# A decoder layer on eight cores: queries normed with tokens over the partitions, context quarters and the last pieces handled in another order

## The chip, the cores and the metric

One Trainium2 chip, all 8 cores, the same program on each with its own inputs; the cores don't talk to each other. The metric is the device time of one execution, in microseconds, of the slowest core.

## What is computed

One decoder layer over 256 tokens of width 2048, all in float32. A normed copy of x goes through one large input projection into three mixers: a gated causal convolution, attention with a forget gate (8 heads of 128, here "fox") and attention over 256 memory tokens (4 heads of 256, here "mem"). Queries and keys of both attentions are normed per head. The three outputs are projected, gated and summed, projected again and added to x; a squared-ReLU MLP of width 8192 follows.

```python
h = _rms(x, norm1_g);  proj = h @ w_in          # conv b, c, v | fox q, k, v, f | mem q | 3 gates
y_conv = conv_bg * _causal_dwconv(conv_cg * conv_v, conv_w);  o_conv = y_conv @ w_conv_out
fq = _rms(fq.reshape(b, s, 8, 128), fox_q_g);  fk = _rms(fk.reshape(b, s, 8, 128), fox_k_g)
o_fox = _forgetting_attention(fq, fk, fv, log_sigmoid(f_logit + b_f)) @ w_fox_out
kv = _rms(mem, mem_norm_g) @ w_mem_kv           # keys and values of the memory
o_mem = softmax(_rms(qm) @ _rms(km).T / 16) @ vm @ w_mem_out
x = x + (g0 * o_conv + g1 * o_fox + g2 * o_mem) @ w_out
x = x + square(relu(_rms(x, norm2_g) @ w_up)) @ w_down
```

`_rms` divides by the root of the mean square over the last axis (plus 1e-6) and multiplies by a gain.

## The kernel before

**Tiling.** A core owns 64 tokens (four groups) and one half of the 2048 output columns. Keys and values are needed for all 256 tokens, so each core makes them whole, from `ctx_parts` (the context: mem first, then x). Every matmul is made in split precision: a float32 weight is the sum of `whi` (rounded) and `wlo` (the rest), and so is the left operand.

**The weight stream.** All weights of a core lie in memory in the order of use, as 256 pieces ("slots", N = 256) of 1 MB: 128 partitions by four blocks of 512 columns. SyncE issues them in order (L386 to L397) into `raw`, a ring of 6 pieces; it may load piece n when TensorE has used piece n - 6. ScalarE rounds each piece into `whi` in two halves (`split_hi`, L426), VectorE subtracts to get `wlo` (`split_lo`, L669; it writes into the memory of `raw`), TensorE multiplies (`products`, L1028 to L1065). "Heavy" pieces (keys and values, 256 tokens) need 24 matmuls, the first two kinds (cc, cv) 12, the others 8. Pieces named in FINE are loaded, rounded and subtracted in quarters of 512 columns (L397, L422, L664): before, the first piece and the last six.

**Order.** Each engine runs one list over the slots: at slot n it first does its part of piece n and then whatever is due at n, in program order. When something is due is fixed by lists: EVAC_AT, TURN_AT, TAKE_AT for a block of 512 columns that is finished, CTX_AT for the context quarters, NORM_AT for the queries, UNIT_AT for the attention units. A finished block is evacuated from PSUM by ScalarE (L464, L475) into one of three `stage` buffers, for the folded ones summed by VectorE (L837), turned by TensorE so that channels lie over the partitions (`turn`, L1084 to L1090), and taken from PSUM by ScalarE or VectorE (`take`). A stage buffer is free once block g - 3 is turned.

**Queries before.** Blocks mq0, mq1, fq0, fq1 are turned first. At slots 44, 52, 85, 97 ScalarE squares and copies them (`norm_take`, L512, L513: 128 x 256), TensorE sums the squares over the partitions with a matrix of ones (`norm_sums`, L1127), VectorE makes the variance (L714), ScalarE its root (L518), and VectorE a reciprocal, a Newton step and the products over 128 x 256 or 128 x 128 elements (`norm_scale`, L725 to L737) in the following slots. Keys are normed before they are turned: tokens lie over the partitions, and the factors are a few columns (L744 to L758, L523), applied by ScalarE in place (L534).

**Context.** Four quarters of mem and four of x. At slot CTX_AT ScalarE squares a quarter (L542) and rounds it (L552), at the next slot VectorE adds up the squares (L698, L699), at the second one it makes the low part (L707), which TensorE's heavy pieces and SyncE's next quarter but one (L380) wait for. SyncE issues in program order, so a wait at L380 holds the pieces behind it. At slots 14 and 68 TensorE adds four partial sums with `ones` (L1105, sixteen records each).

**End.** The last block (down, 1) is evacuated, turned, added to `x2` (L828) and stored in one DMA of 128 KB (L408).

Of the kernel before, what the change touches and what calls it, by code (L numbers as in the profile page):

```python
# [22 lines left out]
P = 128  # L23
# [61 lines left out]
FINE = [0] + list(range(N - 6, N))  # L85
# [23 lines left out]
NORMS = [g for g, (b, _) in enumerate(GROUPS) if ORDER[b][0] in ("mq", "fq")]  # L109
KEYS = [b for b in range(B) if ORDER[b][0] in ("mk", "fk")]  # L110
ACT_TAKES = ("cc", "cb", "gate", "mk", "mq", "fk", "fq")
# [22 lines left out]
NORM_AT, EVAC_AT, TURN_AT, TAKE_AT = [], [], [], []  # L134
# [4 lines left out]
for g, (b, t) in enumerate(GROUPS):  # L139
    kind = ORDER[b][0]  # L140
    evac = END[b] + EVAC_LATER.get(ORDER[b], 3)
    if kind in ("mk", "fk"):
        evac = max(evac, (MEM_SUM if kind == "mk" else X_SUM) + 5)
    if g >= STAGES:
        evac = max(evac, TURN_AT[g - STAGES] + 2)
    turn = max(evac + (5 if b in KEYS else 1 if (b, t) in FD else 0), TAKE_AT[g - 2] if g >= 2 else 0, TURN_AT[-1] if g else 0)
    take = turn + TAKE_LATER.get(ORDER[b], 3)
    if g in NORMS:
        take = max(take, NORM_AT[-1] + 8 if NORM_AT else 0, F_SLOT + 12 if kind == "fq" else 0)
        NORM_AT.append(take)  # L150
    EVAC_AT.append(evac)
    TURN_AT.append(turn)
    TAKE_AT.append(take)
# [20 lines left out]
for u in range(UNITS):  # L174
    k, q, v, _ = unit_blocks(u)
    at = max(TAKE_AT[GR[k, 1]], NORM_AT[NORMS.index(GR[q, 0])] + 6, EVACUATED_AT[EV[v, 1]] - 9,
# [5 lines left out]
    if u == 3:  # L182
        at = max(at, NORM_AT[-1] + 2)
# [7 lines left out]
assert all(at + 2 < X_SUM or at > F_SLOT + 11 for at in NORM_AT)  # L191
# [14 lines left out]
B_HI, B_LO, B_SLOT = T, T + 32, 19  # L206

# [7 lines left out]
def build(nc, t_in, out):  # L215
    ctx = ExitStack()
    with ctx:
# [53 lines left out]
        norm_raw, norm_sq = sb("norm_raw", [P, CHUNKS * T]), sb("norm_sq", [P, CHUNKS * T])  # L271
        norm_var, norm_inv = sb("norm_var", [P, CHUNKS * T]), sb("norm_inv", [P, CHUNKS * T])
# [15 lines left out]
        sm = sb("sm", [P, 160])  # L288
# [8 lines left out]
        key_ss, key_var, key_root, key_inv, key_tmp, key_scale = (small(2 * CHUNKS) for _ in range(6))  # L297
        q_gain = small(3)
# [24 lines left out]
        def attn_bank(u):  # L323
# [6 lines left out]
        evacuated, folded, turned = sem("evacuated"), sem("folded"), sem("turned")  # L330
        act_took, dve_took = sem("act_took"), sem("dve_took")
# [10 lines left out]
        squared, norm_summed, norm_var_ready, norm_root, normed = (  # L342
            sem("squared"), sem("norm_summed"), sem("norm_var_ready"), sem("norm_root"), sem("normed"))
# [13 lines left out]
        def norm_width(i):  # L357

            return CHUNKS * T // (2 if ORDER[GROUPS[NORMS[i]][0]][0] == "mq" else 1)

        def key_heads(b):
            return CHUNKS // (2 if ORDER[b][0] == "mk" else 1)
# [11 lines left out]
        def _(sp):  # L374
            def load_context(j):
                which, q = divmod(j, QUARTERS)
                src = (mem_dram, x_dram)[which].rearrange("p (k m) -> p k m", k=KT)
                if j >= 2:

                    sp.wait_ge(ctx_ready, j - 1)  # L380
                sp.dma_start(ctx_raw[:, j % 2], src[:, PK * q:PK * (q + 1), :]).then_inc(ctx_landed[j % 2], 16)
# [22 lines left out]
            for j in range(OUT_COLS // COLS):  # L404

                sp.wait_ge(out_ready, j + 1)
                s = slice(CHUNKS * T * j, CHUNKS * T * (j + 1))
                sp.dma_start(out[:, s], out_sb[:].rearrange("p c m -> p (c m)")[:, s]).then_inc(stored, 16)  # L408
            sp.wait_ge(stored, 16 * (OUT_COLS // COLS))

        @block.scalar
        def _(act):
# [19 lines left out]
            def evacuate(i):  # L432
# [33 lines left out]
                if b in KEYS:  # L466
# [7 lines left out]
                    act.activation(key_sq[:, t, :], acc(b, t), ACT.Square, scale=scale).then_inc(key_squared, 1)  # L474
                act.activation(dst, acc(b, t)[0:rows, :], ACT.Copy, scale=scale).then_inc(evacuated, 1)  # L475

            def take(g):
# [4 lines left out]
                if b in KEYS:  # L482
# [10 lines left out]
                    return  # L493
                if kind == "cc":
# [11 lines left out]
            def norm_take(i):  # L506
                g = NORMS[i]
                act.wait_ge(turned, g + 1)
                if i:

                    act.wait_ge(normed, i)
# [801 lines left out]
```

## Time and profile before

| | us |
|---|---|
| median of 3 runs | 868.1 (862.85 to 874.14) |
| the profiled execution | 853.77 |
| its span on the slowest core (core 1) | 852.2 |
| spans of the eight cores | 844.1 to 852.2 |
| PE, DVE, ACT busy | 737.7, 719.9, 635.0 |

The profile is of the slowest core of one execution. Its time is its span and 1.6 us around it. The three other runs took 9 to 20 us more than the profiled one. Busy PE time counts pipelined matmuls whose records overlap. A line L... is a line of the kernel before.

### The profile page before, as it was taken

Reading aid. Unit: us, or ns where it says so; the run is one execution under the profiler, and the core shown is the slowest. Engines: PE = TensorE matmul, PEld = TensorE weight load, DVE = VectorE, ACT = ScalarE, POOL = GpSimd, SP = SyncE. Lnnn points to the kernel's source line nnn. Section 1 sums busy time; section 2 is a strip of 40 time slices with the busy share of each in tenths; the row PEclk is TensorE's granted clock in tenths of the full one; section 3 lists DMA queues with packets and bytes.
Section 4 is the critical chain, followed back from the end, with each engine's and each line's share of the span. In section 5 each row is a group of like instructions: output and inputs, shape, how many; then the busy total and the mean of one; then the engine's idle time right before and its main releaser. Section 6 shows DMA issues by size and latency. Waiting matters only on the chain.

```text
span 852.2 us, 11733 instructions; the slowest of 8 cores (844.1 to 852.2 us)
## 1 busy us (share of the span) xinstructions
PE 737.7 (87%) x3188; PEld 536.6 (63%) x3188; DVE 719.9 (84%) x853; ACT 635.0 (75%) x783; POOL 0.2 (0%) x4
## 2 busy tenths in 40 slices
PE   3799999999989999999998778878787787776787
PEld 2467686777768877877776655656555455454444
DVE  4878878899989599898878899899888888887786
ACT  3866777879988598898687776667677777766675
POOL 0000000000000000000000000000000000000000
PEclk9899999999999999999999899979999999999998
DMA  8999999999999899999999999999999999999995
GB/s 242 323 319 298 333 332 328 315 311 332 307 328 312 275 321 327 324 338 328 324 327 341 341 338 320 341 326 329 335 344 344 330 330 342 345 336 326 346 334 195
DMA packets 41903, 274.60 MB, mean 322 GB/s; under 512 B 4656, under 2 KB 5232, under 8 KB 9968
## 3 DMA queue, kind: packets, MB, share of 16 engines
q1 hardware_dynamic: 41840, 273.86, 97.1%
q8 instruction: 28, 0.46, 0.2%
q14 instruction: 35, 0.29, 0.1%
HBM read 273.57 MB, written 0.26 MB: 321 GB/s over the span
## 4 chain that ended last, share of the span: by engine, by line
DMA 37%; PE 36%; DVE 14%; issue 6%; ACT 5%; SPq 1%; DVEq 0%; ACTq 0%
DMA raw<-in_w 37%; PE bank L1064 9%; DVE wlo L669 9%; PE bank L1065 8%; PE bank L1028 5%; PE bank L1030 5%; PE bank L1029 5%; ACT whi L426 4%; DVE wlo L664 1%; PE bank L1090 1%; DVE parts L707 1%; PE bank L1035 1%; PE bank L1037 1%; PE bank L1036 1%; PE bank L1088 0%
## 5 line engine op out<-in xcount | busy, mean ns | idle before, releaser
L669 DVE TENSOR_TENSOR wlo<-raw,whi 128x1024 fp32r<-128x1024 f32 x498 | 583.9, 1220 | 87.3 <-ACT whi L426 83.6
L426 ACT ACTIVATE whi<-raw 128x1024 fp32r<-128x1024 f32 x498 | 498.1, 1052 | 177.0 <-DMA raw<-in_w 176.2
L1064 PE MATMUL bank<-whi,h_parts 128*128 128x512 f32 x256 | 111.6, 436 | 38.5 <-DVE wlo L669 38.1
L1064 PE MATMUL bank<-whi,own_parts 128*128 128x512 f32 x288 | 116.9, 406 | 3.7 <-DVE wlo L669 3.4
L1065 PE MATMUL bank<-wlo,own_parts 128*128 128x512 f32 x288 | 113.5, 394 | 0.0
L1028 PE MATMUL bank<-whi,parts 128*128 128x512 f32 x256 | 102.6, 401 | 10.1 <-DVE wlo L669 7.7
L1065 PE MATMUL bank<-wlo,h_parts 128*128 128x512 f32 x256 | 103.0, 402 | 0.0
L1030 PE MATMUL bank<-wlo,parts 128*128 128x512 f32 x256 | 100.4, 392 | 0.0
L1029 PE MATMUL bank<-whi,parts 128*128 128x512 f32 x256 | 100.4, 392 | 0.0
L1064 PEld LDWEIGHTS bank<-whi,h_parts 128*128 128x128 f32 x256 | 49.4, 193 | 80.8 <-issue 73.9
L1064 PE MATMUL bank<-whi,parts 128*128 128x512 f32 x128 | 56.3, 440 | 23.0 <-DVE wlo L669 20.4
L1064 PEld LDWEIGHTS bank<-whi,own_parts 128*128 128x128 f32 x288 | 54.0, 188 | 22.2 <-issue 10.9
L1028 PEld LDWEIGHTS bank<-whi,parts 128*128 128x128 f32 x256 | 48.4, 189 | 25.1 <-issue 14.9
L1065 PEld LDWEIGHTS bank<-wlo,own_parts 128*128 128x128 f32 x288 | 54.2, 188 | 11.0
L1064 PEld LDWEIGHTS bank<-whi,parts 128*128 128x128 f32 x128 | 24.4, 191 | 49.3 <-issue 46.5
L1030 PEld LDWEIGHTS bank<-wlo,parts 128*128 128x128 f32 x256 | 48.4, 189 | 10.5
L1029 PEld LDWEIGHTS bank<-whi,parts 128*128 128x128 f32 x256 | 48.5, 190 | 9.4
L1065 PEld LDWEIGHTS bank<-wlo,h_parts 128*128 128x128 f32 x256 | 49.8, 194 | 6.6
L1065 PE MATMUL bank<-wlo,parts 128*128 128x512 f32 x128 | 51.3, 400 | 0.0
L1035 PE MATMUL bank<-whi,own_lo 128*66 128x512 f32 x64 | 27.3, 427 | 15.9 <-DVE wlo L664 11.4
L1064 PE MATMUL bank<-whi,merged_parts 128*128 128x512 f32 x64 | 28.2, 441 | 10.0 <-DVE wlo L669 8.0
L1090 PEld LDWEIGHTS bank<-col,stage 128*128 128x128 f32 x208 | 29.2, 203 | 3.9 <-issue 1.4
(178 smaller groups left out, 702.4 us busy)
## 6 DMA issues: line engine op xcount, KB each, us to landing
raw<-in_w SPq DMA_DIRECT2D x249, 1024.0 KB, 11.8
raw<-in_w SPq DMA_DIRECT2D x28, 256.0 KB, 12.4
ctx_raw<-in_mem_t SPq DMA_DIRECT2D x4, 512.0 KB, 11.9
ctx_raw<-in_x_t SPq DMA_DIRECT2D x4, 512.0 KB, 9.1
own_raw<-in_own_t SPq DMA_DIRECT2D x1, 528.0 KB, 4.3
out<-out_sb SPq DMA_DIRECT2D x2, 128.0 KB, 5.4
col<-in_col SPq DMA_DIRECT2D x1, 203.0 KB, 2.5
late<-in_late SPq DMA_DIRECT2D x1, 128.0 KB, 10.6
```

The lines of the kernel that those rows point to most:

```text
L426: act.activation(whi[:, n % HI_RING, s], raw[:, n % RING, s], ACT.Copy).then_inc(hi_ready, 1)
L664: dve.tensor_tensor(lo[:, s], src[:, s], hi[:, s].bitcast(F32), ALU.subtract).then_inc(fine_lo, 1)
L669: dve.tensor_tensor(lo[:, s], src[:, s], hi[:, s].bitcast(F32), ALU.subtract).then_inc(lo_ready, 1)
L707: ins = dve.scalar_tensor_tensor(ctx_parts[:, 1, k, :], ctx_raw[:, j % 2, kk, :], col[:, at:at + 1], ctx_parts[:, 0, k, :].bitcast(F32), A ...
L1028: pe.matmul(acc(b, t), ctx_parts[:, 1, k, s], hi[:, kk, :], start=first, stop=False)
L1029: pe.matmul(acc(b, t), ctx_parts[:, 0, k, s], hi[:, kk, :], start=False, stop=False)
L1030: ins = pe.matmul(acc(b, t), ctx_parts[:, 0, k, s], lo[:, kk, :], start=False, stop=last)
L1035: pe.matmul(dst, own_lo[:, k, :], hi[:, kk, :], start=first, stop=False)
L1036: pe.matmul(dst, own_parts[:, k, 0:TH], hi[:, kk, :], start=False, stop=False)
L1064: pe.matmul(acc(b, 0), lhs, hi[:, kk, :], start=first, stop=False)
L1065: ins = pe.matmul(acc(b, 0), lhs, lo[:, kk, :], start=False, stop=last)
L1090: ins = pe.matmul(turn_bank(g)[:, T * c:T * (c + 1)], src, fold, start=True, stop=True)
```

## The change

Queries are squared, summed over the columns of a head and scaled while tokens still lie over the partitions (64 rows by 512 columns in `stage`), as keys are, and then turned; the gains are applied when they are taken from PSUM. NORM_AT and the sums by TensorE are gone; a query block is turned 6 slots after its evacuation (1 before). With these lists mq0, mq1, fq0, fq1 are turned at slots 46, 50, 83, 99 (before 41, 45, 78, 94), gate block 5 is evacuated at 85 (82), gate block 7 at 101 (99), the second half of the last fox keys is turned at 102 (99); the attention units keep their slots. A context quarter is rounded before it is squared, its low part is made one slot earlier, its sums one slot later, and VectorE keeps a running total, so that TensorE has one partial sum to add. The squares of the core's own tokens are added by halving instead of one strided reduction, one slot later. FINE is the first piece and the last one. The last block is evacuated, turned, added and stored in two halves.

```diff
-FINE = [0] + list(range(N - 6, N))
+FINE = [0, N - 1]
...
-    evac = END[b] + EVAC_LATER.get(ORDER[b], 3)
+    evac = max(END[b] + EVAC_LATER.get(ORDER[b], 3), OWN_SUM + 6)
...
-    turn = max(evac + (5 if b in KEYS else 1 if (b, t) in FD else 0), TAKE_AT[g - 2] if g >= 2 else 0, TURN_AT[-1] if g else 0)
+    turn = max(evac + (5 if b in KEYS else 6 if b in QUERIES else 1 if (b, t) in FD else 0), TAKE_AT[g - 2] if g >= 2 else 0, TURN_AT[-1] if g else 0)
...
# SyncE
                     sp.wait_ge(ctx_ready, j - 1)
+                    sp.wait_ge(ctx_squared, j - 1)
...
-            for j in range(OUT_COLS // COLS):
+            cuts = [CHUNKS * T * j for j in range(OUT_COLS // COLS)] + [OUT_CHUNKS * T - CHUNKS * T // 2, OUT_CHUNKS * T]
+            for j in range(len(cuts) - 1):
...
# ScalarE
+                if kind == "down" and g == LAST_GROUP:
+                    left, right = slice(0, COLS // 2), slice(COLS // 2, COLS)
+                    act.activation(dst[:, left], acc(b, t)[:, left], ACT.Copy).then_inc(evacuated, 1)
+                    act.activation(dst[:, right], acc(b, t)[:, right], ACT.Copy).then_inc(right_evacuated, 1)
...
+                if b in QUERIES:                                   # take
+                    act.wait_ge(gained_ready, 1)
+                    n_parts, of = (2, q_mem) if kind == "mq" else (1, q_fox)
+                    for j in range(n_parts):
...
+                                              ACT.Copy, scale=q_gain[:, g_at:g_at + 1])
...
+            def query_square(i):                                   # slot EVAC_AT + 1
+                act.wait_ge(folded, FD[b, 0] + 1)
...
+                act.activation(query_sq[:], stage[0:T, GR[b, 0] % STAGES, :], ACT.Square).then_inc(query_squared, 1)
+            def query_sqrt(i):                                     # slot EVAC_AT + 4
...
+                act.activation(query_root[:, 0:h], query_var[:, 0:h], ACT.Sqrt).then_inc(query_root_ready, 1)
+            def query_scaling(i):                                  # slot EVAC_AT + 6
...
+                for head in range(h):                              # h is 2 for mq, 4 for fq
+                    v = stage[0:T, GR[b, 0] % STAGES, COLS // h * head:COLS // h * (head + 1)]
+                    ins = act.activation(v, v, ACT.Copy, scale=query_scale[:, head:head + 1])
...
                     if n == at:
+                        context_hi(j)
+                    if n == at + (j % QUARTERS < QUARTERS - 1):
                         context_square(j)
-                        context_hi(j)
...
# VectorE
-                dve.tensor_tensor(ss_part[:, j % QUARTERS, :], ctx_sq[:, 0], ctx_sq[:, 1], ALU.add).then_inc(ss_ready, 1)
+                total = ss_part[:, 0, :]
+                if j % QUARTERS == 0:
+                    dve.tensor_tensor(total, ctx_sq[:, 0], ctx_sq[:, 1], ALU.add).then_inc(ss_ready, 1)
+                else:
+                    step(dve.tensor_tensor(ctx_sq[:, 0], ctx_sq[:, 0], ctx_sq[:, 1], ALU.add))
+                    dve.tensor_tensor(total, total, ctx_sq[:, 0], ALU.add).then_inc(ss_ready, 1)
...
+            def query_variance(i):                                 # slot EVAC_AT + 2
...
+                step(dve.tensor_reduce(query_ss[:, 0:h], query_sq[:].rearrange("p (h m) -> p h m", h=h), AX_X, ALU.add))
+                dve.tensor_scalar(query_var[:, 0:h], query_ss[:, 0:h], float(h) / COLS, EPS, ALU.mult, ALU.add
...
+            def query_inverse(i):                                  # slot EVAC_AT + 4
...
+                step(dve.reciprocal(y, query_root[:, 0:h]))
+                newton(query_var[:, 0:h], y, u)
...
+                dve.tensor_tensor(query_scale[:, 0:h], y, u, ALU.mult).then_inc(query_inverted, 1)
...
                     if n == at + 1:
+                        if j % QUARTERS == QUARTERS - 1:
+                            context_sums(j)
+                        context_lo(j)
+                    if n == at + 2 + (j == 0) and j % QUARTERS < QUARTERS - 1:
                         context_sums(j)
-                    if n == at + 2:
-                        context_lo(j)
...
-                step(dve.tensor_reduce(ss_part[:, 1, 0:TH], own_tmp.rearrange("p k m -> p m k"), AX_X, ALU.add))
+                for k in (KT // 2, KT // 4, KT // 8):
+                    step(dve.tensor_tensor(own_tmp[:, 0:k], own_tmp[:, 0:k], own_tmp[:, k:2 * k], ALU.add))
+                step(dve.tensor_tensor(ss_part[:, 1, 0:TH], own_tmp[:, 0], own_tmp[:, 1], ALU.add))
...
# TensorE
+                if b in QUERIES:                                   # turn
+                    pe.wait_ge(query_scaled, QUERIES.index(b) + 1)
...
+                    if g == LAST_GROUP and c == CHUNKS // 2:
+                        ins.then_inc(left_turned, 1)
+                        pe.wait_ge(right_evacuated, 1)
...
                 for t in range(2):                                 # squares_of_context
-                    for q in range(QUARTERS):
-                        ins = pe.matmul(norm_bank[:, 2 * t:2 * t + 2], ss_part[:, q, P * t:P * (t + 1)],
-                                        ones[:, 0:2], start=q == 0, stop=q == QUARTERS - 1)
+                    ins = pe.matmul(norm_bank[:, 2 * t:2 * t + 2], ss_part[:, 0, P * t:P * (t + 1)], ones[:, 0:2],
+                                    start=True, stop=True)
```

## Rows read from the trace of the kernel before

**Rows 1.** The page: the load queue (packets, MB, share), the chain's shares by engine.

```profile
q1 hardware_dynamic: 41840, 273.86, 97.1%
DMA 37%; PE 36%; DVE 14%; issue 6%; ACT 5%; SPq 1%; DVEq 0%; ACTq 0%
```

**Rows 2.** Windows of core 1: stretch, its length, busy PE, PEld, DVE, ACT, POOL, PEclk, DMA share, GB/s.

```profile
75.00:100.00 25.00, 25.00 (x122) 18.17 (x121) 19.10 (x28) 16.28 (x21) 0.00 (x0) 1.00 0.99 312
250.00:300.00 50.00, 50.00 (x258) 41.12 (x257) 38.37 (x54) 37.98 (x48) 0.00 (x0) 1.00 0.91 295
600.00:800.00 200.00, 154.48 (x617) 101.22 (x618) 167.14 (x172) 140.30 (x156) 0.00 (x0) 0.99 1.00 338
```

**Rows 3.** Windows of core 0, columns as before: the last pieces, and the stretch ahead.

```profile
812.00:839.00 27.00, 21.07 (x70) 12.35 (x69) 20.70 (x29) 19.55 (x29) 0.00 (x0) 0.94 0.90 282
700.00:812.00 112.00, 83.98 (x336) 54.45 (x336) 90.41 (x90) 76.16 (x83) 0.00 (x0) 1.00 1.00 338
```

**Rows 4.** Lines of the DMA issues: duration in ns, min/median/max; then SyncE's timeline.

```profile
L397 SPq DMA_DIRECT2D raw<-in_w x28: 327/646/1698, 2.0 to 835.1; - x28
L390 SPq DMA_DIRECT2D raw<-in_w x249: 327/328/2279, 3.9 to 811.8; - x125
813.27 22.36 SPq L397 DMA_DIRECT2D raw<-in_w  x24
```

**Rows 5.** Groups by line and form: busy us, mean ns of one; rounding whole and in quarters.

```profile
L669 DVE TENSOR_TENSOR wlo<-raw,whi 128x1024 fp32r<-128x1024 f32 x498 | 583.9, 1220 | 87.3 <-ACT whi L426 83.6 <-DVE norm_inv L725 0.7 <-DVE sm L674 0.5
L664 DVE TENSOR_TENSOR wlo<-raw,whi 128x512 fp32r<-128x512 f32 x28 | 18.7, 692 | 3.3 <-ACT whi L422 2.9 <-issue 0.3
```

**Rows 6.** Timeline of the end: start, length, what, idle time before it.

```profile
835.28 9.99 ACT L422 ACTIVATE whi<-raw 128x512 fp32r<-128x512 f32 x15 [2.23 <-DMA raw<-in_w]
847.33 0.60 ACT L475 ACTIVATE stage<-bank 128x512 f32<-128x512 f32 x1 [2.06 <-PE bank L1065]
848.17 1.34 PE L1090 MATMUL bank<-col,stage 128*128 128x64 f32 x8 [1.00 <-ACT stage L475]
849.62 0.43 DVE L828 TENSOR_TENSOR out_sb<-bank,x 128x256 f32<-128x256 f32 x1 [3.29 <-PE bank L1090]
```

**Rows 7.** Timeline of TensorE and VectorE at the context quarters; then SyncE's waits at L380.

```profile
34.20 1.67 DVE L707 SCALAR_TENSOR_TENSOR parts<-ctx_raw,col,parts 128x256 fp32r<-128x256 f32 x4
...
37.26 0.47 PE L1028 MATMUL bank<-whi,parts 128*128 128x512 f32 x1 [2.04 <-DVE wlo L669]
64.81 0.47 PE L1028 MATMUL bank<-whi,parts 128*128 128x512 f32 x1 [2.26 <-DVE parts L707]
76.13 1.84 PE L1105 MATMUL bank<-ones,ss_part 128*128 128x2 f32 x16
...
SPq L380 <- DVE parts L707: 25.1, 6, 5.9
```

**Rows 8.** Groups by line and form: what norms queries, and what norms keys.

```profile
L725 DVE RECIPROCAL norm_inv<-norm_sq 128x256 f32<-128x256 f32 x2 | 3.5, 1744 | 0.0
L464 ACT ACTIVATE stage<-bank 64x512 f32<-64x512 f32 x8 | 4.7, 586 | 0.1
L534 ACT ACTIVATE stage<-stage,sm 128x128 f32<-128x128 f32 x16 | 4.9, 388 | 0.0
L744 DVE TENSOR_REDUCE sm<-key_sq 128x4 f32<-128x1024 f32 x2 | 2.4, 1212 | 0.0
```

**Rows 9.** Timelines of ScalarE (and one row of VectorE) around the fox queries.

```profile
298.12 3.91 ACT L426 ACTIVATE whi<-raw 128x1024 fp32r<-128x1024 f32 x4
302.05 1.28 ACT L597 ACT_TABLE_LOAD   x1
303.34 0.22 ACT L597 ACTIVATE sm<-sm 128x16 f32<-128x16 f32 x1
...
160.18 0.68 ACT L464 ACTIVATE stage<-bank,sm 64x512 f32<-64x512 f32 x1 [3.09 <-PE bank L1084]
...
365.37 1.75 DVE L725 RECIPROCAL norm_inv<-norm_sq 128x256 f32<-128x256 f32 x1
```

More of the change, by code:

```diff
@@ L108 @@
 GR = {bt: g for g, bt in enumerate(GROUPS)}
-NORMS = [g for g, (b, _) in enumerate(GROUPS) if ORDER[b][0] in ("mq", "fq")]
 KEYS = [b for b in range(B) if ORDER[b][0] in ("mk", "fk")]
+QUERIES = [b for b in range(B) if ORDER[b][0] in ("mq", "fq")]
 ACT_TAKES = ("cc", "cb", "gate", "mk", "mq", "fk", "fq")
@@ L297, in build @@
         key_ss, key_var, key_root, key_inv, key_tmp, key_scale = (small(2 * CHUNKS) for _ in range(6))
+        query_ss, query_var, query_root, query_inv, query_tmp, query_scale = (small(CHUNKS)[0:T] for _ in range(6))
         q_gain = small(3)
@@ L631, in _ @@
                     kind = ORDER[GROUPS[g][0]][0]
-                    if n == at and g in NORMS:
-                        norm_take(NORMS.index(g))
-                    elif n == at and kind in ACT_TAKES:
+                    if n == at and kind in ACT_TAKES:
                         take(g)
@@ L826, in take @@
                     dve.tensor_tensor(act_sq[:, c % 2], merge_tmp[:], merge_tmp[:], ALU.mult).then_inc(act_squared, 1)
+                if kind == "down" and g == LAST_GROUP:
+                    mid = CHUNKS * c + CHUNKS // 2
+                    for part_of, half in ((slice(CHUNKS * c, mid), 0), (slice(mid, CHUNKS * (c + 1)), 1)):
+                        if half:
+                            dve.wait_ge(turned, g + 1)
+                            src = turn_bank(g + 1)[:, 0:CHUNKS * T].rearrange("p (c m) -> p c m", c=CHUNKS)
+                        ins = dve.tensor_tensor(out_sb[:, part_of, :], src[:, CHUNKS // 2 * half:CHUNKS // 2 * (half + 1)],
+                                                x2[:, part_of, :], ALU.add)
+                        ins.then_inc(out_ready, 1)
+                    return
                 if kind == "down":
@@ L1089, in turn @@
                     else:
-                        ins = pe.matmul(turn_bank(g)[:, T * c:T * (c + 1)], src, fold, start=True, stop=True)
+                        to = turn_bank(g + 1 if g == LAST_GROUP and c >= CHUNKS // 2 else g)
+                        ins = pe.matmul(to[:, T * c:T * (c + 1)], src, fold, start=True, stop=True)
                 ins.then_inc(turned, 1)
@@ L1219, in _ @@
                 f_events(n)
-                for i, at in enumerate(NORM_AT):
-                    if n == at:
-                        norm_sums(i)
                 for g, at in enumerate(TURN_AT):
```

159 lines of the change are left out of this document (62 added, 97 removed).

## The prediction, made before the change was run

> **What bounds the kernel now.** I read the page's queue and chain first. The load queue is busy for 97.1% of the span, yet the chain of waits gives DMA 37% and PE 36% [rows 1]: two limits take turns. The windows say where. From 600 to 800 us TensorE is busy 154 of 200 us, the stream moves 338 GB/s at a share of 1.00, and so for the second half: there the stream is the limit, and the change touches nothing there. From 75 to 100 and from 250 to 300 us TensorE is busy the whole time and the stream falls to 312 and 295 GB/s [rows 2]. At 338 GB/s these 75 us would hold 1.9 and 6.4 us less: that, and the two ends, is all that can be won. The last pieces are a third kind: core 0 takes 27 us at 282 GB/s after 112 us at 338 [rows 3].
>
> **1. The last pieces, whole but the last.** SyncE issues 24 quarters in 22.36 us, 0.93 us each; a quarter takes 646 ns in the median and up to 1698, a whole piece 328 [rows 4]. A piece in quarters thus costs SyncE 3.7 us, more than the 3.3 us that a piece lasts on average (852.2 / 256): SyncE has become the limit, and the stream thins out. With five pieces whole, five issues replace twenty. The bytes of the 27 us need 27 x 282 / 338 = 22.5 us at the rate ahead, 4.5 less. But part of the 27 us is the stream's run-out, which stays, so I take half, 2.3. VectorE, which runs without a pause through the last 15 quarters that ScalarE rounds in 9.99 us [rows 6], needs 4 x 0.692 = 2.77 us for a piece in quarters and 2 x 1.220 = 2.44 for a whole one [rows 5]: 0.33 less, for 2.75 such pieces on core 1 0.9. Against it, a whole piece can't be begun before its last quarter landed: three quarters of 1.05 MB at 338 GB/s, 2.3 us at worst. I take -2.5, nearest to the half of the stream's loss; ends -5.4 and +2.3.
>
> **2. The last block in halves.** Evacuation 0.60, turn 1.34, addition 0.43 stand in a row with their gaps [rows 6]. With halves, the second evacuation lies beside the first four turns, and half the addition (0.21) beside the last four; what is saved is these two, less one more start of a short ScalarE instruction. -0.4; ends -1.0 (half of 0.60, 1.34 and 0.43, less the second start) and +0.3. SyncE has one more issue of 0.33 us, which lies ahead of the last one.
>
> **3. Context low part one slot earlier.** TensorE waits 2.04 us at 37.26 and 2.26 at 64.81, both times because of L707: at 34.20 VectorE makes it for 1.67 us ahead of the piece's own low part, at 64.81 it comes last itself [rows 7]. One slot earlier, L707 is done when these heavy pieces come: 4.3 us of TensorE, in a stretch that TensorE then bounds up to about 100 us. But the stream has a share of 0.99 there [rows 2] and can only follow by raising its rate, so I take half: -2.1; ends -4.3 and 0. SyncE's six waits at L380, 25.1 us [rows 7], shrink by up to a slot each; the added wait for the square doesn't undo this, since ScalarE makes it at the slot at which VectorE makes the low part. What is queued behind them are pieces; the queue stays full by those in flight, so I count nothing beyond the end above. VectorE's six additions more (0.43 us each, as the 128 x 256 addition in [rows 6]) come a slot later than before, and only the total at slots 14 and 68 waits for them.
>
> **4. One partial sum instead of four.** Sixteen records at 76.13 take 1.84 us [rows 7]; four stay, so 1.38 go, and as many at slot 68, between 250 and 300 us. Both lie in stretches in which TensorE never stops [rows 2]. Half again, since the stream has to follow: -1.4; ends -2.8 and 0. The twelve records of the queries' sums go too; at 0.115 us (1.84 / 16) that is 1.4 in four places, counted at nothing, with -1.4 as an end.
>
> **5. The queries.** VectorE loses four chains with a reciprocal of up to 1.744 us and six operations behind it, and gets a sum over 64 x 512 (half of the keys' 1.212, an estimate [rows 8]) and small columns. ScalarE gets more: a square of 64 x 512 (nearest 0.586), four scalings of 0.388 for a fox block [rows 8], and one pass when a block is taken instead of two. For the mem blocks the stream waits behind nothing of this: counted at nothing. For fq0, slots 81 to 83 get a root with its table, 0.22 + 1.28, and 4 x 0.388 = 1.55, less the evacuation of gate block 5 (0.68) that moves out: +2.3 in a row in which ScalarE goes without a pause from 298.12 on [rows 9]. For fq1, slot 99 gets 1.55 beside the keys' own scalings, and loses 0.68: +0.9; in return the reciprocal of 1.75 at 365.37, behind which the next piece's low part stands on VectorE, goes [rows 9]. Sum 2.3 + 0.9 - 1.8 = +1.4. Ends: -3.5 (both fox reciprocals, nothing added) and +9.4: the 2.3 and 0.9, and two waits of 3.09 as at 160.18, where ScalarE stood before an evacuation until an older block was turned [rows 9]; the new lists put gate blocks 5 and 7 exactly two slots behind such a turn. What is queued behind that wait is the rounding of the next piece, for which VectorE, then TensorE wait; the cover is the two pieces that TensorE still has.
>
> On the table loads: two go (the root of mq1 among the gates, and the way back), one comes at slot 81, since the exponential's table is in use at slot 80 and the logarithm's at 82. The row shows 1.28 us with ScalarE going on at once before and after: the rounding ends at 302.03, the load starts at 302.05, the next function at 303.34 [rows 9].
>
> The Trainium skill's page "ScalarE: Activation LUTs" (section "What ACT_TABLE_LOAD costs") gives 1283 ns for the load and 1380 ns of drain, about 2.66 us for each switch; its section "Table sets: the hidden batching unit" has exponentials done together and then roots, against what slot 81 now does. By it the sum would be 1.4 us higher. The trace agrees with the load and shows no drain ahead of it, so I keep the row.
>
> **6. The own squares.** They move behind the second piece's low part; the first pieces are waited for by everyone, the evacuation of the first block moves from slot 6 to 7, and its bank is needed at slot 10. Nothing, ends -1 and +1.
>
> **Sum.** -2.5 - 0.4 - 2.1 - 1.4 + 1.4 + 0 = -5.0 on an execution of 853.77: 848.8, a ratio of 0.9941. The three runs shown were slower, 862.85 to 874.14, median 868.1. Against that median I predict 863.
>
> **Rivals.**
> *The stream takes it all.* What TensorE saves is waited for at the next landing, as from 600 us on, and only the last block gains. For: 97.1% and shares of 0.99 [rows 1, 2]. Against: 312 and 295 GB/s there. Time: 868.1 - 0.4 = 867.7.
> The Trainium skill's page "DMA: Bandwidth & Descriptors" (section "Bandwidth") gives about 358 GB/s to each of two cores that stream from one memory; the 338 of the steady stretch agrees with such a ceiling.
> *ScalarE in the query windows (slower).* At slots 81 to 85 and 99 to 101 the +9.4 of step 5 becomes TensorE's idle time, as the stretch around 300 us has no slack: 868.1 + 9.4 - 2.9 (steps 1 and 2) = 874.5. It decides once ScalarE is more than the two pieces (some 6.6 us) late. For: its unbroken row from 298 on. Against: VectorE's load falls in the same windows.
> *Everything gets through.* SyncE was the only limit of the end and the context waits cost their full length: -5.4 - 1.0 - 4.3 - 2.8 - 1.4 - 3.5 = -18.4, of which the stream in [rows 2] allows 8.3 for the middle, so -5.4 - 1.0 - 8.3, near -15: 853.
>
> **Chances and range.** Forecast (858 to 866) 0.52; stream 0.22; ScalarE 0.11; everything 0.15. The runs of before lie 5 to 6 us around their median, which each case inherits. 851 to 872 takes in the forecast, the stream rival but for its worst runs, and most of "everything"; it leaves out most of the ScalarE case. 2% is 17.4 us, about what a measurement of this kernel tells from no change: below 850.7 only if "everything" comes with a fast median, 0.08; above 885.5 only if the ScalarE case comes with a slow one, 0.03; within, 0.89.
>
> **What would show it.** Step 1: SyncE's issues at the end take 0.33 us each but the last four, and the last 27 us of the stream run above 300 GB/s. Step 2: 2.7 us from the last evacuation to the last addition become about 2.3. Step 3: no wait of 2 us ahead of the first and third mem pieces, L380 under 15 us in all. Step 4: four records at L1105's place, and 250 to 300 us above 295 GB/s. Step 5: ScalarE rounds slot 83 about 2 us later against slot 80 than now; a TensorE wait for it of more than 3 us there makes the third rival. The prediction is wrong if the end gains nothing though SyncE is free, or if the gains up to 300 us are gone by 450.

## The result, and the profile after

The changed kernel is slower. Its median is 865.4 us over 23 executions, that of the kernel before 864.7 us, also over 23; executions in which one die runs at a lower clock are left out of every ratio, as are the four cores of such a die in the profile of no_dve, and the ratio is 1.0108, 95% interval 1.0075 to 1.014. That is about 9 us lost, where the forecast was 5 us won. That 865.4 lies within the forecast's 858 to 866 is luck: those stood on a median of 868.1 for the kernel before, which is now 864.7, and the change went the other way. The profiled execution took 859.05 us (before 853.77), its longest span is 857.4 us.

The page of the changed kernel, busy time by engine, the load queue, the chain by engine and the two roundings:

```profile
PE 732.8 (85%) x3152; PEld 529.2 (62%) x3152; DVE 714.1 (83%) x850; ACT 637.0 (74%) x787; POOL 0.2 (0%) x4
q1 hardware_dynamic: 39824, 273.85, 95.9%
PE 38%; DMA 36%; DVE 13%; issue 6%; ACT 5%; SPq 1%; DVEq 0%; ACTq 0%
L694 DVE TENSOR_TENSOR wlo<-raw,whi 128x1024 fp32r<-128x1024 f32 x508 | 595.8, 1220 | 99.0 <-ACT whi L424 95.7
L424 ACT ACTIVATE whi<-raw 128x1024 fp32r<-128x1024 f32 x508 | 508.6, 1053 | 175.7 <-DMA raw<-in_w 174.7
```

No duration moved: a half piece's low part takes 1220 ns as in [rows 5]. The queue's share fell from 97.1% [rows 1] to 95.9%, and VectorE's idle time ahead of low parts is 99.0 us where [rows 5] had 87.3. But the two pages are of different cores, 7 and 1, and on core 1 it is 87.5 now: the sums over the span don't say where the time went. The windows of core 0 (columns as in [rows 2]) say that it was not at the end:

```profile
817.00:844.00 27.00, 20.41 (x73) 11.89 (x72) 21.32 (x20) 18.42 (x19) 0.00 (x0) 1.00 0.98 346
818.74:845.74 27.00, 20.43 (x72) 12.11 (x72) 22.11 (x20) 18.59 (x20) 0.00 (x0) 1.00 0.93 330
```

The last pieces now come at 346 GB/s, where [rows 3] had 282. This flatters a little: the window of [rows 3] ends with the last landing, the one from 817 on 1.7 us ahead of it. Up to the last landing the 27 us now have 330 GB/s, so the stream thins out far less. The end of core 0, start, length, what, idle time before it:

```profile
850.58 0.38 ACT L476 ACTIVATE stage<-bank 128x256 f32<-128x256 f32 x1 [2.85 <-PE bank L1100]
851.21 1.07 PE L1134 MATMUL bank<-col,stage 128*128 128x64 f32 x8 [0.79 <-ACT stage L476]
852.39 0.29 DVE L854 TENSOR_TENSOR out_sb<-bank,x 128x128 f32<-128x128 f32 x1 [0.15 <-PE bank L1134]
```

And core 0 of the kernel before:

```profile
842.27 0.60 ACT L475 ACTIVATE stage<-bank 128x512 f32<-128x512 f32 x1 [2.11 <-PE bank L1065]
844.30 0.42 DVE L828 TENSOR_TENSOR out_sb<-bank,x 128x256 f32<-128x256 f32 x1 [3.03 <-PE bank L1090]
```

From the start of the last evacuation to the end of the last addition: 852.68 - 850.58 = 2.10 us, against 844.72 - 842.27 = 2.45. The 850.05 - 847.33 = 2.72 of [rows 6] is core 1, whose turn took 1.34 us, where that of core 0 took 1.08.

To find the loss I set the two traces beside each other slot by slot. A slot is one weight piece; its end is the end of its last product on TensorE. For a stretch of slots I take how much longer it lasts than before, core by core, and give the median of the eight cores; slots 46 to 52, for instance, are the time from the end of slot 46 to the end of slot 52. Two stretches carry the loss: slots 46 to 52, in which the two mem query blocks are normed, +3.9 us (slots 52 to 64 give 2.3 back), and slots 94 to 104, where the second fox query block is, +3.4 us. Slots 80 to 88, with the first fox query block, where the prediction put its charge, are 0.5 longer.

In both stretches TensorE waits for VectorE. Core 1, TensorE's waits (engine, line, for what: us in total, times, longest) from 181.9 to 202.9 us (two lines) and from 342.1 to 377.3 us (one):

```profile
PE bank L1063 <- DVE wlo L694: 1.3, 1, 1.3
PE bank L1099 <- DVE wlo L694: 1.2, 2, 0.7
PE bank L1099 <- DVE wlo L694: 2.1, 1, 2.1
```

In the same slots of the kernel before, core 1's TensorE waits 0.2 and 0.4 us. In the first stretch these waits are 2.2 of the 3.9 us. Part of the rest is no wait but TensorE's own work: the mem query blocks are now turned at slots 46 and 50 (before 41 and 45), so that twelve records of turns lie in the stretch, where four lay, and slots 44 to 46 are 0.7 us shorter. In the second stretch core 1 is 1.7 us longer, but cores 3 to 7 are 3.4 to 4.1 longer: on these five TensorE's granted clock falls right behind the wait. Core 4, whose wait of 2.1 us ended at 356.29 (columns as in [rows 2]):

```profile
357.00:360.40 3.40, 3.40 (x9) 2.45 (x9) 2.85 (x4) 3.40 (x10) 0.00 (x0) 0.50 1.02 342
360.40:363.80 3.40, 3.40 (x16) 2.77 (x16) 3.40 (x4) 2.45 (x3) 0.00 (x0) 1.00 0.98 364
```

For 3.4 us the clock is at 1.2 GHz, half of 2.4, and 9 matmuls start, where 16 do in the 3.4 us behind. On cores 0 to 2 it stays up, and their stretch is 1.7 to 3.1 us longer. In the kernel before no core's clock falls in these slots. What VectorE does instead stands in its own timeline, core 1, ahead of the 2.1 us:

```profile
342.64 0.67 DVE L744 TENSOR_REDUCE sm<-query_sq 64x4 f32<-64x512 f32 x1
343.42 0.16 DVE L745 TENSOR_SCALAR sm<-sm 64x4 f32<-64x4 f32 x1
...
344.95 4.63 DVE L694 TENSOR_TENSOR wlo<-raw,whi 128x1024 fp32r<-128x1024 f32 x4
349.50 0.16 DVE L752 RECIPROCAL sm<-sm 64x4 f32<-64x4 f32 x1
349.77 0.15 DVE L704 TENSOR_TENSOR sm<-sm 64x4 f32<-64x4 f32 x1
350.03 0.15 DVE L705 TENSOR_TENSOR sm<-sm 64x4 f32<-64x4 f32 x1
350.29 0.16 DVE L706 TENSOR_SCALAR sm<-sm 64x4 f32<-64x4 f32 x1
350.62 0.15 DVE L757 TENSOR_TENSOR sm<-sm 64x4 f32<-64x4 f32 x1 [0.17 <-DVE sm L706]
350.73 0.20 DVE L771 RECIPROCAL sm<-sm 128x8 f32<-128x8 f32 x1
...
351.93 0.17 DVE L776 TENSOR_TENSOR sm<-sm 128x8 f32<-128x8 f32 x1 [0.17 <-DVE sm L706]
352.04 7.12 DVE L694 TENSOR_TENSOR wlo<-raw,whi 128x1024 fp32r<-128x1024 f32 x6
```

The inverse of the query block (349.50 to 350.73, five small steps) stands right ahead of the keys' inverse (350.73 to 352.04), and both stand ahead of slot 98's low part, for which TensorE waits until 353.41. From the sum of the query's squares (342.64) to that low part VectorE has no pause of more than 0.17 us, so the sum delays it too. In the kernel before, the keys' inverse stood alone ahead of slot 98's low part, and the queries' reciprocal came four pieces later [rows 9].

### The profile page after: what moved, and what is told of

It reads as the page before. It is cut to its first block, busy times and chain, and to the rows that moved or that the text cites. A ratio compares the mean times of both kernels' runs of the same rounds, so it can differ in the third digit from the quotient of the medians.

```text
span 857.4 us, 11627 instructions; the slowest of 8 cores (847.0 to 857.4 us)
## 1 busy us (share of the span) xinstructions
PE 732.8 (85%) x3152; PEld 529.2 (62%) x3152; DVE 714.1 (83%) x850; ACT 637.0 (74%) x787; POOL 0.2 (0%) x4
## 3 DMA queue, kind: packets, MB, share of 16 engines
q1 hardware_dynamic: 39824, 273.85, 95.9%
## 4 chain that ended last, share of the span: by engine, by line
PE 38%; DMA 36%; DVE 13%; issue 6%; ACT 5%; SPq 1%; DVEq 0%; ACTq 0%
DMA raw<-in_w 36%; PE bank L1099 10%; DVE wlo L694 10%; PE bank L1100 8%; PE bank L1063 5%; PE bank L1065 5%; PE bank L1064 5%; ACT whi L424 4%; PE bank L1131 1%; PE bank L1193 1%; PE bank L1134 1%; SPq L387 0%; PE bank L1205 0%; PE bank L1127 0%; PE bank L1070 0%
## 5 line engine op out<-in xcount | busy, mean ns | idle before, releaser
L694 DVE TENSOR_TENSOR wlo<-raw,whi 128x1024 fp32r<-128x1024 f32 x508 | 595.8, 1220 | 99.0 <-ACT whi L424 95.7
L424 ACT ACTIVATE whi<-raw 128x1024 fp32r<-128x1024 f32 x508 | 508.6, 1053 | 175.7 <-DMA raw<-in_w 174.7
L1099 PE MATMUL bank<-whi,parts 128*128 128x512 f32 x128 | 55.1, 431 | 25.1 <-DVE wlo L694 25.1
L1134 PEld LDWEIGHTS bank<-col,stage 128*128 128x128 f32 x208 | 27.4, 192 | 3.5 <-issue 1.2
## 6 DMA issues: line engine op xcount, KB each, us to landing
raw<-in_w SPq DMA_DIRECT2D x8, 256.0 KB, 10.6
```

The lines of the kernel that those rows point to most:

```text
L424: act.activation(whi[:, n % HI_RING, s], raw[:, n % RING, s], ACT.Copy).then_inc(hi_ready, 1)
L694: dve.tensor_tensor(lo[:, s], src[:, s], hi[:, s].bitcast(F32), ALU.subtract).then_inc(lo_ready, 1)
L1099: pe.matmul(acc(b, 0), lhs, hi[:, kk, :], start=first, stop=False)
L1134: ins = pe.matmul(to[:, T * c:T * (c + 1)], src, fold, start=True, stop=True)
```

## The experiments

**Theory 1**: the queries' new hand-overs between ScalarE and VectorE (square after folding, scaling after inverse) hold the rounding. ScalarE's waits on core 1 from 165 to 205 us in the changed kernel made it look so:

```profile
ACT stage L539 <- DVE sm L757: 2.1, 1, 2.1
ACT query_sq L526 <- DVE stage L868: 2.0, 1, 2.0
```

**Rivals**: A, the context's order costs the time; B, the stage buffers, which the queries now hold longer; C, the added work itself, at slots where an engine has no slack; D, a little of everything.

All measurements first; each entry is in us more (+) or less (-) than in the profile of before, then the ratio to the kernel before with its interval. One profile of before serves for all. Between slots 104 and 248, where the stream sets the pace, profiled executions differ by several us with no edit there, so that stretch isn't in the table, and in the two columns up to slot 44 a difference under 2 us means nothing. tail_2 has too few executions for a ratio, and no_sum and no_inv have the profiled one alone.

| run | 0-20 | 20-44 | 46-52 | 52-64 | 80-88 | 94-104 | 248-255 | ratio |
|---|---|---|---|---|---|---|---|---|
| changed | -1.0 | +3.3 | +3.9 | -2.3 | +0.5 | +3.4 | -2.8 | 1.0108 [1.0075, 1.0140] |
| q_only | +0.8 | +0.9 | +3.9 | -1.8 | +0.4 | +3.8 | -0.2 | 1.0087 [1.0052, 1.0123] |
| no_q | -1.1 | +4.6 | 0.0 | +0.6 | 0.0 | 0.0 | -1.1 | 0.9999 [0.9953, 1.0046] |
| tail_only | +1.4 | +0.2 | 0.0 | +0.3 | 0.0 | +0.3 | -1.3 | 0.9951 [0.9898, 1.0004] |
| ctx_only | -2.6 | +3.2 | 0.0 | +0.6 | 0.0 | 0.0 | +0.8 | 0.9978 [0.9920, 1.0036] |
| ring4 | +0.6 | +3.7 | +1.1 | -0.5 | +1.2 | +3.2 | -1.3 | 1.0064 [1.0029, 1.0099] |
| gap | -0.2 | +2.4 | -0.2 | +1.8 | +1.2 | +1.3 | -1.0 | 1.0077 [1.0052, 1.0103] |
| const | -2.8 | +3.0 | +3.9 | -2.2 | +0.4 | +3.6 | -1.1 | 1.0047 [0.9998, 1.0097] |
| sq2 | -3.2 | +1.5 | +3.9 | -2.4 | +1.3 | +2.9 | -2.7 | 1.0083 [1.0053, 1.0113] |
| no_act | -2.5 | +2.8 | +3.9 | -2.2 | +0.4 | +3.6 | -1.8 | 1.0098 [1.0064, 1.0133] |
| no_dve (cores 0 to 3) | -1.8 | +4.3 | +0.5 | +0.2 | -0.5 | +1.1 | -1.3 | 1.0031 [0.9966, 1.0096] |
| no_sum | -2.1 | +3.8 | +2.6 | -2.0 | +0.4 | +1.6 | -1.0 | - |
| no_inv | +0.9 | +4.0 | +1.9 | -0.9 | +0.4 | +1.9 | -1.1 | - |
| pool | -1.7 | +3.0 | +2.0 | -1.9 | -0.5 | +0.5 | -2.4 | 0.9994 [0.9976, 1.0012] |
| pool_tail | +2.2 | +0.7 | +2.0 | -1.8 | -0.5 | +1.2 | -1.5 | 0.9984 [0.9919, 1.0048] |
| tail_2 | +2.3 | +0.7 | 0.0 | 0.0 | 0.0 | +0.3 | -1.4 | - |

### Which part: q_only, no_q, tail_only, ctx_only

The first is the kernel before with the queries' part of the diff, the second the changed kernel without it, the others the kernel before with the end or the context alone. Core of each edit:

```
q_only     + turn = max(evac + (... 6 if b in QUERIES ...)), query_square/sqrt/scaling, query_variance/inverse
           - norm_take, norm_sums, norm_variance, norm_scale
no_q       the changed kernel with these lines taken back
tail_only  - FINE = [0] + list(range(N - 6, N))
           + FINE = [0, N - 1]          and the last block in two halves
ctx_only   + context_hi(j) at slot at, context_square(j) a slot later, one running total in ss_part[:, 0]
           ... and the own squares summed by VectorE
```

> The kernel before with the queries' change alone; the context's order, the own squares and the end are as before. Theory 1 (the queries' new hand-overs between ScalarE and VectorE hold the rounding of the weights, in the slots of the mem queries, 45 to 52, and of the second fox query, 96 to 100): all of the loss is here and the gain of the end is not, so 8 to 12 us slower than before, ratio 1.009 to 1.014, with the slots' TensorE ends 3 to 4 us late after slot 52 and 5 to 7 us late after slot 100. Rival A (the context's new order and its running sum cost the time, the queries nothing): 0.998 to 1.002. Rival D (both halves cost a little): 1.003 to 1.006.

> The changed kernel with the queries normed as before, after the turn; the end, the context's order, the running sum and the own squares are the changed ones. Theory 1: the gains of the end and of the context are what is left, 2 to 5 us faster than before, ratio 0.994 to 0.998. Rival A (the context's order costs the time): 1.006 to 1.012. Rival D: 1.002 to 1.004.

> The kernel before with the end alone changed: all pieces but the first and the last whole, and the last block in two halves. By the first two steps of the prediction 2.9 us faster, ratio 0.995 to 0.998. Rival E (the stream has the last weights in at the same time, and what the end gains in issues it pays in later roundings): 0.999 to 1.002.

> The kernel before with the context alone changed: its quarters rounded ahead of their squares, one running sum, and the own squares summed by VectorE. By the third and the fourth step of the prediction, taken in full, 3.5 us faster, ratio 0.994 to 0.998. Rival F (the 2 us that the slots 8 to 20 gain are given back at the first light pieces, whose weights land no earlier): 0.998 to 1.002.

q_only loses 0.87% (7.5 us of 861), no_q nothing: the queries are the loss, rival A falls. D has nothing for it in the stretches, which in no_q are at 0.0 where the queries were; no_q's ratio alone, with an interval up to 1.0046, would still allow D's 1.002 to 1.004. But no_q does not show the 2 to 5 us of gain either: the end and the context together are 0.9999 ± 0.0046. By its own stretch the end gains 1.0 to 2.8 us in all runs that have it (q_only and ctx_only, which don't, show -0.2 and +0.8), and the context 1 to 3 us up to slot 20 (not in each run with other edits); ctx_only gives 3.2 back up to slot 44, so rival F is what its columns say, within their 2 us. tail_only reaches 0.9951 with an interval that just takes in 1.

### Hand-overs or buffers: ring4, gap, const, sq2

```
ring4  - RING, HI_RING, STAGES = 6, 4, 3
       + RING, HI_RING, STAGES = 6, 4, 4
gap    as ring4, and slots after the evacuation: square 1 -> 2, variance 2 -> 3,
       root and inverse 4 -> 5, scaling and turn 6 -> 8
const  - act.wait_ge(query_inverted, i + 1)
       - act.activation(v, v, ACT.Copy, scale=query_scale[:, head:head + 1])
       + act.activation(v, v, ACT.Copy, scale=ones[0:T, 0:1])
sq2    square 1 -> 2, variance 2 -> 3, three stage buffers
```

> The changed kernel with four stage buffers in place of three, and nothing else; the evacuations' slots then no longer hang on the turn of the group three back. Theory 1: the hand-overs stay, so little is gained: 1.007 to 1.012 against the kernel before. Rival B (evacuations that wait for the turn of a query's group, 3 to 4 us each in the changed kernel's waits, are the cause): 0.997 to 1.002. Rival C (the added work itself): as the changed kernel, 1.008 to 1.014.

> The changed kernel with four stage buffers and with a slot more between each hand-over of a query: its square two slots after its evacuation (was one), the variance at three (was two), the root and the inverse at five (was four), the scaling and the turn at eight (was six). No work is added or removed. Theory 1: ScalarE and VectorE find their operands ready, most of the loss goes: ratio to the kernel before 0.996 to 1.003. Rival B (the stage buffers, held longer by the queries, are what waits): the same as the run with four buffers alone. Rival C (it is ScalarE's and VectorE's added work itself, with the rounding short of slack): no better than the changed kernel, 1.008 to 1.014.

> The changed kernel, but ScalarE scales the queries by a constant and no longer waits for VectorE's inverse; the variance, the root and the inverse are still worked out, and are not used (the queries are then not normed). It takes away the wait of 2.1 us for the inverse and none of the work. Theory 1 (hand-overs): the loss in slots 46 to 52 goes, about half of the whole: ratio to the kernel before 1.002 to 1.006. Rival C (the work itself, at slots where ScalarE and VectorE have no slack): as the changed kernel, 1.007 to 1.011.

> The changed kernel with the queries' square and variance one slot later each, all else in place: ScalarE's wait of 2 us for VectorE's folding at slot 45 should go, no work is taken away. Theory 1, in the form that the square's wait is what holds the mem queries' stretch: that stretch within 1.5 us of before, the other unchanged at 3.4, ratio 1.003 to 1.008. Rival C (VectorE's work and where it stands): 3 to 4 us in the first stretch as before this edit, ratio 1.007 to 1.012.

const takes away ScalarE's wait of 2.1 us for the inverse, and both stretches last as long as before that edit, 3.9 and 3.6: what ScalarE waited for there cost nothing. const's ratio, 1.0047, lies where Theory 1 had it, but its interval takes in most of rival C's range too; the stretches decide. sq2 takes away its wait for the folding; the first stretch stays at 3.9. sq2 is not clean, as it makes the root wait instead; ScalarE's waits of sq2, core 1, 165 to 205 us:

```profile
ACT sm L531 <- DVE sm L745: 4.4, 2, 3.8
ACT whi L424 <- DMA raw<-in_w: 0.7, 1, 0.7
```

Even with 3.8 us there the stretch did not grow. Theory 1 falls: ScalarE's waits are the sign of a VectorE that is late, not the cause. ring4 and gap shorten the first stretch to 1.1 and -0.2, and gap the second to 1.3, yet their ratios are 1.0064 and 1.0077: slots 52 to 64, which gave 2.3 back, give back 0.5 and cost 1.8, and slots 80 to 88 cost 1.2. Moving the same work to other slots moved the price. In gap's second stretch TensorE still waits 2.15 us (median of the cores); it is shorter because turns have left it, ten records where the changed kernel has sixteen. gap's interval leaves out Theory 1's 0.996 to 1.003, and ring4's leaves out rival B's 0.997 to 1.002; ring4's second stretch is at 3.2.

### Whose work: no_act, no_dve, pool

```
no_act  - for head in range(h): act.activation(v, v, ACT.Copy, scale=query_scale[:, head:head + 1])
        + act.activation(query_tail[:, 0:h], query_scale[:, 0:h], ACT.Copy)
no_dve  as const, and query_variance, query_inverse and query_sqrt are not called
pool    - dve: query_variance, query_inverse        - act: query_sqrt
        + pool: v[:, :, 0:m] + v[:, :, m:2 * m] until one column is left; var; tensor_tensor(var, -0.5, ALU.pow)
```

> The changed kernel with ScalarE's scalings of the queries left out (the queries are not normed; in their place one copy of 64 by 4 to 64 by 8 elements or less): sums, variances, roots and inverses are still worked out, the order of the hand-overs stands. Rival C with VectorE's work as the cause: the two stretches still take 3 to 4 us and 2.5 to 3.5 us more than before, ratio 1.006 to 1.011. If ScalarE's scalings (1.7 us of the mem queries' stretch, 1.2 us of the second fox query's) were the cause: stretches within 1.5 us of before, ratio 0.998 to 1.004.

> As the run before it, and the queries' sums, variances, roots and inverses are left out too (the queries are not normed): ScalarE still squares and scales, VectorE does nothing for the queries and ScalarE takes no root for them. Rival C, with VectorE's new work (0.6 and 0.2 us for the sum and the variance, some 0.9 us for the inverse, a block) as its larger part: 0.999 to 1.004. Rival C with ScalarE's square and scalings (0.5 to 0.7 and 1.0 to 1.2 us a block) as its larger part: 1.004 to 1.009. Theory 1: the same as the run with the constant alone.

> The changed kernel with the queries' statistics on the idle GpSimd: the sums of squares by halving adds, the variance, and its power of minus one half, which takes the place of ScalarE's root and of VectorE's inverse; ScalarE's square and scalings stay where they are, and so do all slots. Rival C with VectorE's new work as the cause: the stretch of slots 46 to 52 takes at most 1 us more than before (changed kernel 3.9) and that of slots 94 to 104 at most 1.5 us more (changed kernel 3.4); what is left is the gain of the end, ratio to the kernel before 0.994 to 1.003. Theory 1 (hand-overs; GpSimd's chain is longer than VectorE's): as the changed kernel or worse, 1.006 to 1.014. If it were the work of ScalarE: 1.005 to 1.010.

Without ScalarE's scalings the stretches are unchanged (3.9, 3.6) and the kernel as slow (1.0098). With the statistics on GpSimd, ScalarE's square and scalings in place and a longer chain of hand-overs, the second stretch falls to 0.5, no core's clock falls in it, and the ratio falls to 0.9994. Its interval (0.9976 to 1.0012) lies wholly below the changed kernel's (1.0075 to 1.0140), and the ratio is that of no_q, 0.9999: the whole loss of the queries is gone. So it is **VectorE's new work for the queries**; rival C, in that form. pool also leaves out ScalarE's root. In the two stretches that is 0.2 us of ScalarE a block, with no table load that the kernel before doesn't have there; at slots 80 to 88, where the root brings a load of its own, it can't be told apart from VectorE's work. no_dve agrees by its stretches, its ratio alone (1.0031, interval to 1.0096) would not decide. VectorE in pool, core 1, at the place shown above:

```profile
345.84 0.20 DVE L772 RECIPROCAL sm<-sm 128x8 f32<-128x8 f32 x1
...
347.03 0.17 DVE L777 TENSOR_TENSOR sm<-sm 128x8 f32<-128x8 f32 x1 [0.17 <-DVE sm L725]
347.14 4.63 DVE L713 TENSOR_TENSOR wlo<-raw,whi 128x1024 fp32r<-128x1024 f32 x4
353.43 2.36 DVE L713 TENSOR_TENSOR wlo<-raw,whi 128x1024 fp32r<-128x1024 f32 x2 [1.66 <-ACT whi L424]
```

The keys' inverse stands alone again, and soon VectorE waits for ScalarE, 1.66 us, where in the changed kernel it went on for six low parts. The first stretch stays 2.0 longer, and I expected at most 1. In it ScalarE's square waits for GpSimd's power, which frees query_sq, and behind the square VectorE waits for ScalarE (165 to 198 us, core 1):

```profile
ACT query_sq L526 <- POOL sm L684: 3.3, 1, 3.3
L684 POOL TENSOR_TENSOR sm<-sm,minus_half 64x2 f32<-64x2 f32 x2 | 4.3, 2170 | 0.4 <-POOL sm L681 0.2
173.33 2.77 DVE L713 TENSOR_TENSOR wlo<-raw,whi 128x1024 fp32r<-128x1024 f32 x2 [1.49 <-ACT whi L424]
```

no_dve, which turns the blocks at the same slots and makes no statistics on any engine, is 0.5 longer there, and its TensorE doesn't wait in the stretch at all. So some 0.5 of the 2.0 goes with the turns that moved and some 1.5 with GpSimd's chain, an estimate from the two runs; the wait for the power was not taken away alone.

### Which part of that work: no_sum, no_inv; and a faster kernel: pool_tail, tail_2

```
no_sum     - dve.tensor_reduce(query_ss[:, 0:h], query_sq ...)    variance from a constant
no_inv     - query_inverse(i)                                     scaling by a constant
pool_tail  the kernel before + FINE = [0, N - 1] and the last halves + the queries as in pool
tail_2     tail_only once more
```

> The changed kernel with the reduction of the queries' squares left out (the variance is worked out from a constant, so the queries are not normed); variance, root and inverse stay where they are. If the reduction is the cause: the two stretches at most 1.5 us longer than before. If the inverse is: 3 to 4 us longer. If both count: about 2 in each.

> The changed kernel with the queries scaled by a constant and VectorE's inverse left out (the queries are not normed); the sum, the variance and ScalarE's root stay. If the inverse's five small dependent steps are what holds VectorE: slots 46 to 52 at most 1.5 us longer than before and 94 to 104 at most 1.5 us longer. If it is the sum: 3 to 4 us in both, as in the changed kernel. If both parts count: about 2 in each.

> The kernel before with the end's change and with the queries normed ahead of the turn, their statistics on GpSimd; the context's order is the one of before. By the stretches of the runs so far: the end gains 1 to 2.7 us, the queries cost nothing that lasts, 1 to 4 us faster than before, ratio 0.995 to 0.999. Rival G (the end's gain is one only of the profile's last stretch, the stream sets the time): 0.999 to 1.002.

> The kernel before with the end's change alone, once more, with less scatter wanted than the interval of 1 per cent of the first time: by its last stretch (1.3 us less than before) ratio 0.996 to 0.999; rival G: 0.999 to 1.002.

Both parts count. Without the sum the stretches are at 2.6 and 1.6, without the inverse at 1.9 and 1.9, with both 3.9 and 3.4. VectorE's rows of the changed kernel, core 1, slots 46 to 50, give their sizes:

```profile
178.94 0.67 DVE L744 TENSOR_REDUCE sm<-query_sq 64x2 f32<-64x512 f32 x1
179.72 0.16 DVE L745 TENSOR_SCALAR sm<-sm 64x2 f32<-64x2 f32 x1
179.80 0.41 DVE L791 TENSOR_TENSOR conv<-conv_u,col 128x256 f32<-128x256 f32 x1
...
186.72 0.15 DVE L752 RECIPROCAL sm<-sm 64x2 f32<-64x2 f32 x1
186.98 0.15 DVE L704 TENSOR_TENSOR sm<-sm 64x2 f32<-64x2 f32 x1
...
187.83 0.15 DVE L757 TENSOR_TENSOR sm<-sm 64x2 f32<-64x2 f32 x1 [0.17 <-DVE sm L706]
187.93 3.50 DVE L694 TENSOR_TENSOR wlo<-raw,whi 128x1024 fp32r<-128x1024 f32 x3
```

Sum and variance hold VectorE for 179.80 - 178.94 = 0.86 us, the inverse for 187.93 - 186.72 = 1.21: 2.1 us a block. TensorE's wait at slot 98, shown above, is 2.1 too. With either part left out, TensorE's waits in the second stretch are 1.3 us (no_sum) and 1.5 (no_inv), and no core's clock falls in it. In all, five steps of 0.15 us take 1.2, because they start 0.26 to 0.34 us apart, each behind the one it depends on.

The Trainium skill, "VectorE: DVE Perf Modes", section "The TRN2 errata — SBUF-src ops pay a fixed extra latency per instruction", gives (N + 151)/0.96 ns for an fp32 `tensor_tensor` add over N columns, measured there at 512 and 2048: an estimate of 159 ns for a step of two columns. The trace agrees: the steps L704 and L757 take 152 to 155 ns. The chain is longer than the sum of its steps, as the starts 0.26 us and more apart show.

pool_tail is at 0.9984 with an interval that takes in 1; tail_2's stretch at the end, -1.4, repeats tail_only's. Neither settles whether the end alone is worth its 1 to 3 us in the kernel's time. No kernel tried is shown to be faster than the one before.

## Why the prediction was wrong, step by step

- **Step 5, the queries, is the step that failed.** It forecast +1.4; q_only measured +7.5 (4.5 to 10.6). Three terms were wrong. First, VectorE's new work was named ("a sum over 64 x 512 ... and small columns") and given no price and no place; it is 2.1 us a block. Second, the mem blocks were counted at nothing, with the stream as the cover; slots 46 to 52 are 3.9 longer, of which slots 52 to 64 give 2.3 back and slots 44 to 46 another 0.7. TensorE waited only 0.2 us there before, but VectorE was close behind: core 1's low part of slot 47 was done at 183.22 us, 1.6 us ahead of the end of slot 46 on TensorE (184.82). Third, the credit of 1.8 for the reciprocal at 365.37 [rows 9] was not to be had: TensorE's waits from slot 94 to 104 were 0.4 us in all on that core, and the new inverse stands four pieces earlier, next to the keys' inverse, ahead of a low part that TensorE waits for. What was charged is ScalarE's root and scalings at slots 81 to 83, +2.3 (its terms add up to 2.37). Against slot 80, ScalarE's rounding ends 0.7 us later than before at slot 83 and 1.85 later at slot 84, so it did come late, and slots 80 to 88 are 0.5 longer on TensorE: most of this was covered. Nor did the prediction have the clock: on five cores 3.4 us at half clock followed the wait at slot 98.
- **The slower rival** had the sign, and the stretch around slot 100, but the wrong engine: it priced ScalarE's waits for the stage buffers, up to 3.09 each. They are there (2.4 us at L462 on core 1), and pool shortens them to 0.9 with ScalarE's square and scalings unchanged.
- **Steps 1 and 2, the end**: forecast -2.9. Slots 248 to 255 are 2.8 shorter in the changed kernel and 1.0 to 2.7 in the other runs with that edit; the stream went above 300 GB/s as the step's sign asked (330 up to the last landing), and on core 0 2.45 became 2.10, 0.35 of the 0.4 forecast. The mechanism is right; that the kernel's time follows is open (0.9951 to 0.9984).
- **Step 3, the context**: forecast -2.1. TensorE's waits of 2.04 and 2.26 [rows 7] became 0.84 and 1.82 on core 1, so 1.6 of the 4.3 us were saved there, and SyncE's waits for the low parts fell from 25.1 us to 6.0, as the step's sign asked. Slots 8 to 20 end 1.3 to 1.4 us earlier in the changed kernel, counted from the start of the span, though single cores lie between 5.6 earlier and 1.3 later. By slot 23 the slots end 0.9 us later than before. The prediction had set "the gains up to 300 us are gone" as its own proof of error: they are gone at the first light pieces, some 110 us in. That these pieces land no earlier was read from the slots, not tried.
- **Step 4, one partial sum**: sixteen records of 1.84 us [rows 7] became four:

```profile
74.50 0.50 PE L1148 MATMUL bank<-ones,ss_part 128*128 128x2 f32 x4
```

  That is 1.34 of the 1.38 forecast, but its share in the time can't be told apart from step 3's, and the half that was credited, 1.4 with slot 68, is not seen after slot 23. The step's sign, 250 to 300 us above 295 GB/s, came (308 on core 1), and the gain did not.
- **The table loads** came as forecast, one fewer in all: core 1 has eleven, before twelve. ScalarE's for the queries' root in the changed kernel, core 1:

```profile
L531 ACT ACT_TABLE_LOAD x2 | 2.6, 1283 | 0.0
```

  The load takes 1283 ns, as the Trainium skill's page "ScalarE: Activation LUTs" says in "What ACT_TABLE_LOAD costs". The idle time ahead of it is 0.0, so the 1380 ns of drain don't show as a pause here either. What the load at slot 81 costs TensorE was not tried alone: slots 80 to 88 are 0.5 longer in all.
- **The sum** had all gains of the middle reach the end at half price, and the only loss on an engine that wasn't the limit. no_q measures those gains together with the end at -0.1 us (-4 to +4) where the sum had -6.4.

## What to carry to other kernels

A step that leaves one engine lands on another: price it there at the slot where it is issued, by the work queued in front of the product's last input, and not by the engine's mean share. VectorE, at 83% of the span, makes the last operand of every product and had no slack in its full stretches; 2 us of small steps in front of one low part were 2 us of TensorE, and on five cores 3.4 us at half clock came on top. And a wait of a third engine that lasts as long as the loss may be only its shadow: take the wait away alone, and the work alone, before believing either.

## What was not expected of the hardware

Five dependent steps of VectorE on 64 x 2 or 64 x 4 elements take 1.2 us, as much as the low part of half a piece (1220 ns for 128 x 1024): here their number counts and their size hardly (0.15 to 0.16 us a step for two columns as for four). On GpSimd the same kind of step varied: the power of 64 x 2 took 2170 ns on average from 160 to 200 us, that of 64 x 4 1010 ns at 330 us. It ran there for 32.0 us in all on the slowest core, with VectorE's low parts at 1250 ns in the first of the stretches against 1219 in the changed kernel, and the kernel's time was not longer for it.
